# Modulation, weight rounding, attention's divisions and the first transposes of each sublayer, put in another order

**Trace summary.** One profiled execution on the slowest core, in us unless ns is written; L12 is line 12 of the kernel. 1 busy time (PEld: TensorE's weight loads), 2 busy tenths in 40 slices (PEclk: granted clock), 3 DMA queues, 4 the chain that ended last, 5 costly groups with the idle time before them and its releaser, 6 DMA issues. The chain is left out here.

```text
span 1446.5 us, 17140 instructions
## 1 busy us (share of the span) xinstructions
PE 1349.6 (93%) x6555; PEld 1094.9 (76%) x6555; DVE 829.5 (57%) x1393; ACT 553.1 (38%) x770; POOL 37.5 (3%) x45
## 2 busy tenths in 40 slices
PE   2797888889999999997999999999979999999998
PEld 1675666678888888886788888888768888888886
DVE  6748585867777777755566864432554344343445
ACT  5354553463131231336667611132464123132332
POOL 0000000000000000000001310002000000000000
PEclk9988999989999999998999989999999999999999
DMA  9326211636555556422423222203113322333221
GB/s 322 116 65 196 82 59 58 204 98 209 188 175 175 174 194 202 155 88 61 143 84 120 80 73 69 82 30 117 59 59 94 110 88 87 93 101 96 87 87 59
DMA packets 151619, 167.85 MB, mean 116 GB/s; under 512 B 22766, under 2 KB 125052, under 8 KB 151292
## 3 DMA queue, kind: packets, MB, share of 16 engines
q1 hardware_dynamic: 146476, 164.26, 35.0%
q10 hardware_dynamic: 5072, 2.62, 0.6%
HBM read 157.96 MB, written 8.91 MB: 115 GB/s over the span
## 5 line engine op out<-in xcount | busy, mean ns | idle before, releaser
L158 DVE TENSOR_TENSOR w_lo<-w_raw,w_hi 128x2048 fp32r<-128x2048 f32 (+2 forms) x98 | 219.1, 2236 | 172.9 <-ACT w_hi L153 172.9
L153 ACT ACTIVATE w_hi<-w_raw 128x2048 fp32r<-128x2048 f32 (+2 forms) x98 | 182.2, 1859 | 274.2 <-PE bank L165 242.5
L163 PE MATMUL bank<-h_hi_mlp,w_lo 128*128 128x512 f32 x512 | 205.6, 402 | 2.2 <-DVE h_lo_mlp L485 2.2
L163 PE MATMUL bank<-w_hi,mlp_u_lo 128*128 128x512 f32 x512 | 204.3, 399 | 0.0
L165 PE MATMUL bank<-h_hi_mlp,w_hi 128*128 128x512 f32 x512 | 203.1, 397 | 0.0
L164 PE MATMUL bank<-h_lo_mlp,w_hi 128*128 128x512 f32 x512 | 203.0, 397 | 0.0
L165 PE MATMUL bank<-w_hi,mlp_u_hi 128*128 128x512 f32 x512 | 203.0, 396 | 0.0
L164 PE MATMUL bank<-w_lo,mlp_u_hi 128*128 128x512 f32 x512 | 202.9, 396 | 0.0
L297 DVE SCALAR_TENSOR_TENSOR ada_acc<-ada_raw,c_act,ada_acc 128x256 f32<-128x256 f32 x280 | 135.7, 485 | 9.6
L1205 ACT ACTIVATE mlp_relu<-bank 128x512 f32<-128x512 f32 x64 | 38.1, 595 | 220.0 <-PE bank L165 220.0
L163 PEld LDWEIGHTS bank<-h_hi_mlp,w_lo 128*128 128x128 f32 x512 | 96.7, 189 | 25.6 <-DVE h_lo_mlp L485 3.4
(11 more groups left out here) (320 smaller groups left out, 1964.2 us busy)
## 6 DMA issues: line engine op xcount, KB each, us to landing
w_raw<-in_ffn_w SPq DMA_DIRECT2D x64, 1024.0 KB, 5.4
ada_raw<-in_ada_w SPq DMA_DIRECT2D x44, 1024.0 KB, 5.2
w_raw<-in_gdn_w_in SPq DMA_DIRECT2D x16, 1024.0 KB, 6.0
w_raw<-in_mla_w_o SPq DMA_DIRECT2D x4, 1024.0 KB, 7.6
w_raw<-in_gdn_w_o SPq DMA_DIRECT2D x4, 1024.0 KB, 5.0
w_raw<-in_mla_w_in SPq DMA_DIRECT2D x4, 640.0 KB, 7.0
x<-in_x ACTq DMA_DIRECT2D x4, 512.0 KB, 7.7
v_tok<-in_ada_w SPq DMA_DIRECT2D x2, 1024.0 KB, 10.8
```

Of the source, the lines that this page charges most:

```text
L153: act.activation(w_hi[n % 2][:, 0:size[n]], w_raw[n % 2][:, 0:size[n]], ACT.Copy).then_inc(w_hi_ready, 1)
L158: dve.tensor_tensor(w_lo[n % 2][:, 0:size[n]], w_raw[n % 2][:, 0:size[n]], w_hi[n % 2][:, 0:size[n]].bitcast(F32), ALU.subtract).then_inc( ...
L163: pe.matmul(ps, s_lo, m_hi, start=first, stop=False)
```

**Starting point.**

| what | value |
|---|---|
| median of 3 runs (lowest, highest) | 1451.82 us (1446.99, 1452.21) |
| profiled execution: time / span | 1448.29 / 1446.5 us |
| TensorE busy in the span | 1349.6 us (93%) |
| VectorE, ScalarE busy | 829.5 us (57%), 553.1 us (38%) |
| mean granted TensorE clock | 0.971 |

**Task.**

```python
c_act = silu(c)
for i in range(2):
    sh_m, sc_m, gt_m, sh_f, sc_f, gt_f = split(c_act @ ada_w[i] + ada_b[i], 6)
    h = rms_norm(x, sandwich_g[i, 0]) * (1 + sc_m) + sh_m
    y = mla_mixer(h, ...) if i == 0 else gdn_mixer(h, ...)
    x = x + gt_m * rms_norm(y, sandwich_g[i, 1])
    h = rms_norm(x, sandwich_g[i, 2]) * (1 + sc_f) + sh_f
    y = square(relu(h @ ffn_w1[i])) @ ffn_w2[i]
    x = x + gt_f * rms_norm(y, sandwich_g[i, 3])

# in mla_mixer, per head and block of 128 queries
s = (q_nope @ k_nope.T + q_rope @ k_rope.T) * scale
o = softmax(where(mask, s, neg)) @ v
```

**Change tried.**

- The first eight modulation pieces: piece 4 is multiplied by TensorE directly; VectorE's steps on the others are spread between the remainders of the weights and of h; each later reduction on TensorE stands ahead of the six tiles of the odd step, not behind three of them.
- The other pieces of the first layer: three are finished in the up projections, two are multiplied in attention, five in the out projection, the last of which is reduced behind token tile 2 of its last part.
- Attention: peaks are scaled and sums inverted for two items at once, a pair's division comes one pair later, and turning and values one pair later still, with six buffers for the probabilities in place of four.
- Changes of sublayer: the remainder of the next weight piece and the scaling of the tiles go behind the last token tile, three of four tiles are scaled on VectorE, and TensorE turns one to three column blocks of x before the block of instructions ends.

```diff
         ADA_FIRST, PAIRS = 8, 4
         ADA_ORDER = [m for j in range(PAIRS) for m in (j, PAIRS + j)]
 
-        ADA_UP, ADA_ATT = range(8, 12), range(12, 16)
-        ADA_OUT = [[16, 17], [18], [19], []]
-        ADA_REDUCE = {(0, 0): 12, (0, 1): 13, (0, 2): 14, (0, 3): 15, (1, 1): 16, (1, 3): 17, (2, 3): 18, (3, 1): 19}
+        ADA_DVE = [m for m in ADA_ORDER if m != PAIRS]
+
+        UP_STEPS, ADA_UP, ADA_ATT = (4, 4, 4, 4, 12, 12), {2: 8, 4: 9, 5: 10}, range(13, 15)
+        ADA_OUT = [[15, 16], [17], [18, 19], []]
+        ADA_REDUCE = {(0, 0): 11, (0, 1): 12, (0, 2): 13, (0, 3): 14, (1, 1): 15, (1, 3): 16, (2, 1): 17, (3, 1): 18, (3, 2): 19}
         ADA_MLP = 20
         ada_stack = root.enter_context(ExitStack())
...
@@ -236,10 +238,12 @@
             slot = ada_slot(m)
             if m < ADA_FIRST:
 
-                if m % PAIRS == PAIRS - 1:
-                    sp.wait_ge(first_step, KD * (1 + m // PAIRS))
+                if m == PAIRS - 1:
+                    sp.wait_ge(first_step, KD)
+                elif m == 2 * PAIRS - 1:
+                    sp.wait_ge(first_reduced, 1)
             elif m < ADA_FIRST + 2:
-                sp.wait_ge(first_step, KD * (m - 1))
+                sp.wait_ge(first_step, KD * (m - 2))
             else:
                 sp.wait_ge(ada_step, KD * (m - 1 - ADA_FIRST) + KD * 8 * g)
             src = a["ada_w"][layer].rearrange("(k p) n -> p k n", p=P)[
...
@@ -249,21 +253,32 @@
         def ada_slot(m):
             return ADA_ORDER.index(m) % 6 if m < ADA_FIRST else m % 2
 
-        def first_multiply(dve, m):
+        def first_multiply(dve, m, part=range(KD)):
 
             acc, raw = first_acc[m], ada_slots[ada_slot(m)]
-            at = KD * ADA_ORDER.index(m)
-            dve.wait_ge(ada_loaded[ada_slot(m)], 16 if m % PAIRS < PAIRS - 1 else 32)
-            dve.tensor_scalar(acc, raw[:, 0], c_act[:, 0:1], None, ALU.mult).then_inc(first_step, 1)
-            for k in range(1, KD):
-                dve.wait_ge(first_step, at + k)
-                dve.scalar_tensor_tensor(acc, raw[:, k], c_act[:, k:k + 1], acc, ALU.mult, ALU.add).then_inc(first_step, 1)
+            at = KD * ADA_DVE.index(m)
+            for k in part:
+                if k == 0:
+                    dve.wait_ge(ada_loaded[ada_slot(m)], 16 if m % PAIRS < PAIRS - 1 else 32)
+                    dve.tensor_scalar(acc, raw[:, 0], c_act[:, 0:1], None, ALU.mult).then_inc(first_step, 1)
+                else:
+                    dve.wait_ge(first_step, at + k)
+                    dve.scalar_tensor_tensor(acc, raw[:, k], c_act[:, k:k + 1], acc, ALU.mult, ALU.add).then_inc(first_step, 1)
+
+        def first_on_pe(pe):
+            raw = ada_slots[ada_slot(PAIRS)]
+            pe.wait_ge(ada_loaded[ada_slot(PAIRS)], 16)
+            for i in range(2):
+                at = 2 * PAIRS + i
+                for k in range(KD):
+                    pe.matmul(mod_bank[:, at:at + 1], raw[:, k, P * i:P * i + P], c_act[:, k:k + 1],
+                              start=k == 0, stop=k == KD - 1)
 
         def first_reduce(pe, j):
-            pe.wait_ge(first_step, 2 * KD * (j + 1))
+            pe.wait_ge(first_step, KD * (2 * j + 1))
             if j:
                 pe.wait_ge(ada_done, 2 * j)
-            for m in (j, PAIRS + j):
+            for m in (j, PAIRS + j) if j else (0,):
                 for i in range(2):
                     last = pe.matmul(mod_bank[:, 2 * m + i:2 * m + i + 1], first_acc[m][:, P * i:P * i + P], ones[:, 0:1],
...
@@ -387,12 +402,10 @@
                 if t and not last:
                     act.wait_ge(x_new, TT * b + t)
                     root_x(act, b + 1, t - 1)
-                if t == 2 and not last:
-                    scale_x(act, b + 1, 0)
             if not last:
                 act.wait_ge(x_new, TT * b + TT)
                 root_x(act, b + 1, TT - 1)
-                scale_x(act, b + 1, TT - 1)
+                scale_x(act, b + 1, 0)
 
         def scale_x_beside(dve, B, t):
...
@@ -425,26 +438,24 @@
             dve.wait_ge(x_root, TT * B + t + 1)
             dve.reciprocal(col(X_INV, t), col(X_ROOT, t)).then_inc(x_inv, 1)
 
-        def edge_dve(dve, b, output, scaled, last=False):
+        def edge_dve(dve, b, output, scaled, late, last=False):
 
             for t in range(TT):
                 output(t)
                 if t:
                     new_x(dve, b, t - 1)
-                if t == 3 and not last:
-                    inverse_x(dve, b + 1, 1)
-                    scale_x_beside(dve, b + 1, 1)
                 sum_y(dve, b, t)
                 scaled(t)
-                if t == 2 and not last:
-                    inverse_x(dve, b + 1, 0)
                 dve.wait_ge(y_root, TT * b + t + 1)
                 dve.reciprocal(col(Y_INV, t), col(Y_ROOT, t)).then_inc(y_inv, 1)
             new_x(dve, b, TT - 1)
             if not last:
-                inverse_x(dve, b + 1, 2)
-                scale_x_beside(dve, b + 1, 2)
-                inverse_x(dve, b + 1, 3)
+                for t in range(TT):
+                    inverse_x(dve, b + 1, t)
+                    if t:
+                        scale_x_beside(dve, b + 1, t)
+
+                late()
 
 
...
@@ -458,8 +469,19 @@
             last.then_inc(xs_turned, 1)
 
         def turn_ahead(pe, B, k, into):
-            for j in range(0 if k == 0 else k + AHEAD - 1, min(k + AHEAD, KD)):
+            for j in range(turned_early[B] if k == 0 else k + AHEAD - 1, min(k + AHEAD, KD)):
                 turn_x(pe, B, j, into)
+
+
+        turned_early = {1: 3, 2: 1, 3: 3}
+
+        def turn_early(pe, B, into):
+            for t in range(TT):
+                wait_scaled(pe, B, t)
+                for k in range(turned_early[B]):
+                    last = pe.transpose(into[k][:, P * t:P * t + P], y_t[:, t, P * k:P * k + P], ident)
+                    if t == TT - 1:
+                        last.then_inc(xs_turned, 1)
 
         def modulate_h(act, B, l, s, hf, h_hi, into, between=None):
...
@@ -617,15 +642,19 @@
                         pe.wait_ge(w_lo_ready, j + 1)
                         pe.wait_ge(h_lo_ready, k + 1)
                         for t in range(6):
-                            if k % 2 and t == 3:
+                            if k % 2 and t == 0:
                                 first_reduce(pe, j + 1)
                             last = low_product(k, t)
                     last.then_inc(tile_done, 1)
                 turn_x(pe, 0, KD - 1, turn_bank)
                 pe.wait_ge(w_lo_ready, PAIRS)
+                pe.wait_ge(h_lo_ready, KD - 1)
+
+                for t in range(3):
+                    low_product(KD - 2, t)
                 pe.wait_ge(h_lo_ready, KD)
                 for t in range(6):
-                    for k in (KD - 2, KD - 1):
+                    for k in (KD - 2, KD - 1)[t < 3:]:
                         last = low_product(k, t)
                     last.then_inc(tile_done, 1)
                     if t:
...
@@ -784,17 +813,23 @@
                     dve.wait_ge(h_hi_ready, k + 1)
                     dve.tensor_tensor(h_lo[:, k], hf[k % 2][:], h_hi[:, k].bitcast(F32), ALU.subtract).then_inc(h_lo_ready, 1)
 
-                for t in range(TT - 1):
+                for t in range(TT):
+                    first_multiply(dve, 0, range(2 * t, 2 * t + 2))
                     inverse_x(dve, 0, t)
                 for j in range(PAIRS):
-                    first_multiply(dve, j)
-                    if j == 0:
-                        inverse_x(dve, 0, TT - 1)
-                    first_multiply(dve, PAIRS + j)
+                    rest_weights(dve, j)
                     first_finish(dve, j)
-                    rest_weights(dve, j)
+
+                    more = j + 1 < PAIRS
+                    if more:
+                        first_multiply(dve, j + 1, range(3))
                     rest_x(2 * j)
+                    if more:
+                        first_multiply(dve, j + 1, range(3, 6))
                     rest_x(2 * j + 1)
+                    if more:
+                        first_multiply(dve, j + 1, range(6, KD))
+                        first_multiply(dve, PAIRS + j + 1)
                 rest_weights(dve, N_UQ)
                 for t in range(KQ):
...
@@ -820,17 +855,18 @@
                 for n in range(N_UQ, N_WO):
                     if n > N_UQ:
                         rest_weights(dve, n + 1)
+                    at = sum(UP_STEPS[:n - N_UQ])
+                    for step_at in range(at, at + UP_STEPS[n - N_UQ]):
+                        ada_multiply(dve, ADA_FIRST + step_at // KD, part=(step_at % KD,))
                     if n < N_UKV:
                         dve.wait_ge(tile_done, tiles_to[n] + 3)
                         rope_dve(dve, up_bank(n, 2)[:], q_rope[:, n - N_UQ], n - N_UQ + 1)
-                    if n - N_UQ < len(ADA_UP):
-                        ada_multiply(dve, ADA_UP[n - N_UQ])
                     if n == N_UQ:
```

(130 more changed lines are left out.)

**Estimate beforehand.** Where the change acts, TensorE was taken to be short of operands rather than of speed. The terms 5 + 2 + 6 + 4 = 17 us led from 1451.8 to about 1435 us, between 1423 and 1446 us in 8 of 10 cases.

**Outcome.** Change in run time: -0.99%.

The kernel with the change took 1435.81 us (median of 8 runs, 1429.58 to 1443.17), against 1450.68 us for the kernel before (median of 8, 1446.99 to 1452.21): ratio 0.9901, 95% interval 0.9882 to 0.992. The number of runs differs from kernel to kernel because disturbed runs are left out.

A forecast was written before the change was run, and what follows sets the result against it.

The forecast's parts named there:

- 5 ahead of attention: Ahead of attention, waits of 9.7 us for VectorE products and 3.5 us for weight remainders shrink; 5 us won.
- 2 in the projections: In the projections that follow, the products of modulation come in small parts; 2 us won.
- 6 in attention: In attention, about 6 us of the 10.0 us of waits for the turned probabilities go, with what the higher clock gives.
- 4 at the changes of sublayer: At the three changes of sublayer, the two later waits shorten by about 2 us each, the first by 0.
- placing the reduction ahead of the odd step gives some of it back: Ahead of attention, the reduction before all six tiles brings back part of the removed wait; no separate size given.
- a pipeline one pair deeper removes latency: In attention, waits are latency; depth, pairwise reciprocals and 16 fewer VectorE modulation steps remove about 6 us, with the higher clock.
- the later reduction of modulation piece 19 to cancel the gain: At the first change of sublayer, this reduction one token tile later, with VectorE's edge work behind it, leaves 0 us.
- At the later two 2 us each: At the later two changes of sublayer, moving 2.29 us of weight remainder and transposing early win about 2 us each.
- TensorE to be busy without a gap elsewhere: Outside the places where the change acts, TensorE has no gap and nothing changes; 0 us.

**Why the total was met and its terms were not.**

The forecast was 17 us, as 5 ahead of attention, 2 in the projections, 6 in attention and 4 at the changes of sublayer; 14.9 us were measured. The total came out near by luck: terms that were too small and terms that were too large cancelled, as 5.8, 9.9, 1.0 and a loss of 3.0 us were measured. The main cause of the gain is the new distribution of the later modulation pieces over the stages. With that part alone the kernel took 1430.7 us against 1450.9 (ratio 0.9877, interval 0.9834 to 0.9919; four runs, 1428.9 to 1440.7 us), at least as much of a gain as that of the whole change. By its trace it shortens the q, key and value products by 9.9 us and attention by 7.0 us, and lengthens the first change of sublayer by 2.1 us.

**Ahead of attention, forecast 5 us: right in mechanism and in size.** With only the new order of the first eight modulation pieces the kernel took 1445.1 us, 5.8 us less. The wait for the early reductions went from 9.7 to 5.5 us. The nine products ahead of the last wait did their part too: the wait for the remainders of h went from 3.0 to 0.5 us (total, times, longest; before, then after; PE is TensorE, DVE VectorE).

```profile
PE bank L163 <- DVE h_lo_mla L785: 3.0, 3, 2.3
...
PE bank L163 <- DVE h_lo_mla L814: 0.5, 2, 0.4
```

The forecast that placing the reduction ahead of the odd step gives some of it back fits: two of the three waits that are left are 2.7 us long. No run had the reductions in their old place beside the new steps, so what the place costs is not shown.

**Projections, forecast 2 us: the mechanism was right, the term was mis-sized; it measured 9.9 us.** The stretch of q, keys and values went from 63.0 to 53.1 us in the whole change, and to 53.0 or 53.1 us in every kernel with the new distribution. I had counted only the waits for the weight remainders, 3.5 us. There were 8.2 us of waits in the stretch (3.5, and 4.7 in which TensorE stood in front of a reduction until VectorE had worked off whole pieces of eight steps); 2.6 us are left. That is 5.6 us. The other 4.3 us are TensorE's busy time, 53.9 against 49.6 us for the same work: the granted clock there was 0.92 and is now 1.00. (In the four kernels with the new distribution it is 1.00 there, in the four without it 0.89 to 0.92.) So in this stretch the waits that went away gave back three quarters of their length once more as clock. The Trainium skill, "TensorE: Matmul & The Clock Gate", Part 1, has it that "the default state is throttled, and activity releases the throttle"; the stretch agrees, with fewer waits and a clock of 1.00.

**Attention, forecast 6 us: the step that a pipeline one pair deeper removes latency failed.** Attention took 76.0 us after 77.0. The gain that was forecast is there, and comes with the lighter VectorE alone: with the old order of attention and the new distribution of the pieces it took 70.0 us, and 68.3 with the rest of the change as well. The deeper pipeline took it back: with the old order put back the whole kernel took 1427.7 us, 8.1 us less than with the new one. And with only the new order of attention TensorE's wait for the turned probabilities was 11.4 us, where it had been 10.0. The turning of the next pair still waits for the copy of the last one, and on ScalarE that copy still stood behind the next pair's exponentials, which wait for VectorE. Depth moved the turning and the copy by one pair together, so the round trip stayed in the loop. That this copy is the cause is shown: with it moved ahead of the exponentials and nothing else changed, attention took 65.1 us and the kernel 1422.4 us. Of the 10.9 us that attention lost by it, 6.9 were idle time of TensorE and 4.0 its busy time, at a clock of 1.00 in place of 0.93. Whether the copy alone, moved in the old order, would do as well was not run. In the new order the exponentials also start later, since both peaks are scaled at once: from the first mask to the copy, a pair with 512 keys took 3.50 us (168.17 to 171.67), and 2.98 us in the kernel before (189.65 to 192.63). This last point is read from the traces, and no run tried it by itself. By the Trainium skill, "TensorE: Matmul & The Clock Gate", the opening table, ScalarE's queue is a strict FIFO; the trace agrees, since the input of one such copy was ready at 168.35 us, ScalarE was idle, and the copy did not start until 171.67.

**Changes of sublayer, forecast 4 us won: the step failed, and 3.0 us were lost.** The gaps between the last product of a sublayer and the first of the next were 12.6, 11.8 and 10.4 us, and are 15.1, 11.5 and 11.2. At the first I had taken the later reduction of modulation piece 19 to cancel the gain. The direction was right, but there was hardly a gain to cancel: with the new distribution of the pieces alone, and the old order at the changes, the gap grew by 2.1 us, and with the new order alone it shrank by 0.3. At the later two 2 us each were forecast; with the new order alone they measured 11.6 and 11.2 us. The wait for the last tile did shorten there, from 8.4 and 7.0 to 6.6 and 5.5 us. What failed is that the forecast put at nothing what the early transposes delay. They now stand ahead of the block's end, and the factor for the next sublayer (`coef`) waits for that end. Rows picked from the first change of sublayer, in order of time (start, length, what ended the idle time before; PEq is TensorE's sequencer at a block's end), first from the kernel before and then from the changed one:

```profile
292.30 0.17 DVE L479 SCALAR_TENSOR_TENSOR coef<-coef,vec 128x8 f32<-128x8 f32 x1 [1.50 <-PEq L1060]
292.45 2.79 PE L457 MATMUL bank<-const,y 128*128 128x128 f32 x12 [9.30 <-PEq L1060]
295.85 0.80 PE L163 MATMUL bank<-h_hi_mlp,w_lo 128*128 128x512 f32 x1 [0.61 <-DVE h_lo_mlp L485]
...
261.90 0.42 DVE L326 TENSOR_REDUCE ada_sum<-bank 128x2 f32<-128x256 f32 x1 [2.40 <-PE bank L320]
262.44 0.15 DVE L430 TENSOR_TENSOR tok<-tok 128x1 f32<-128x1 f32 x1
...
274.13 2.28 DVE L158 TENSOR_TENSOR w_lo<-w_raw,w_hi 128x2048 fp32r<-128x2048 f32 x1
274.18 2.82 PE L482 MATMUL bank<-const,y 128*128 128x128 f32 x12 [9.52 <-ACT y L395]
277.33 0.17 DVE L501 SCALAR_TENSOR_TENSOR coef<-coef,vec 128x8 f32<-128x8 f32 x1 [0.92 <-PEq L1110]
279.84 0.77 PE L163 MATMUL bank<-h_hi_mlp,w_lo 128*128 128x512 f32 x1 [2.84 <-DVE h_lo_mlp L507]
```

The norm's first sum starts at 262.44 us, right behind the reduction of the late piece. Further down, the factor ran beside the transposes before the change (292.30 and 292.45). Now it starts at 277.33, when the transposes are over (274.18 + 2.82 = 277.00), and TensorE then waits 2.84 us for the first remainder of h. From the first transpose to the first product are 5.66 us in place of 3.40. The third change is alike: 5.67 in place of 3.40 us, which is more than the 1.5 us by which the first wait shortened. The weight remainder is not what holds the factor in these rows: it ends at 276.41 us (274.13 + 2.28), ahead of the transposes. At the second change only one column block is turned early, and there the remainder ends last (659.79 against 658.67 us); 4.99 us stand in place of 3.41. No run moved the transposes or the remainder alone.

**Not forecast.** The prediction took TensorE to be busy without a gap elsewhere, and nothing to change there. The delta rule, which the change leaves alone, has 4.3 us of idle time, and it was 5.0 us faster in the profiled run of the change. That is its clock: TensorE's busy time for the same 2085 matmuls went from 337.1 to 331.8 us, and the idle time did not fall. In the kernels with only the new order of attention, or only that at the changes of sublayer, the same stretch took 346.6 us. The three kernels with most of the change took 336.3 to 338.8 us and the five others 341.2 to 346.6, one trace each, so it is not excluded that what runs ahead of the stretch shifts its clock. The traces show 18.8 us less (1446.5 to 1427.7) where the medians show 14.9. A difference of 5.0 us in this stretch would be enough for that, but what it took in the other runs is not shown.

**What to carry to other kernels.**

A pipeline gets no looser by depth if an in-order engine keeps a short copy behind an operation of the newest item: order each engine's queue by what is ready first, then count the stages. When an engine that is not the bottleneck carries deferred work, spread it in small parts between the operations that others wait for, and price each removed wait with the clock that it may give back. Work moved ahead of a block's end delays whatever the next stage starts at that end, so that has to be moved ahead as well.

**What the runs showed of the hardware.**

The clock falls at short waits, and not each time at the same one. In the kernel before, in the delta rule, TensorE waited once for 1.31 us, as its operations in order of time show:

```profile
841.58 0.40 PE L165 MATMUL bank<-h_hi_gdn,w_hi 128*128 128x512 f32 x1
843.29 0.46 PE L1575 MATMUL bank<-work,inv_t 128*128 128x64 f32 x2 [1.31 <-DVE work L2046]
```

Around that wait, by windows (length; busy time of TensorE, its weight loads, VectorE, ScalarE and GpSimd, with counts; granted clock; DMA share; GB/s):

```profile
840.00:842.00 2.00, 1.98 (x14) 1.50 (x13) 1.93 (x5) 0.00 (x0) 0.01 (x1) 1.00 0.00 0
842.00:844.00 2.00, 0.71 (x5) 0.71 (x5) 2.00 (x5) 0.00 (x0) 1.80 (x1) 0.89 0.01 4
844.00:846.00 2.00, 2.00 (x10) 2.00 (x10) 1.93 (x4) 0.00 (x0) 0.00 (x0) 0.50 0.00 0
...
854.00:856.00 2.00, 2.00 (x18) 1.86 (x16) 0.03 (x1) 0.00 (x0) 0.00 (x0) 1.00 0.00 0
```

The clock went from 1.00 to 0.50 (1.2 GHz) and came back only some 10 us later. The same wait after the change:

```profile
823.00:825.00 2.00, 2.00 (x19) 1.96 (x18) 1.93 (x3) 0.00 (x0) 0.00 (x0) 1.00 0.00 0
825.00:827.00 2.00, 0.69 (x5) 0.25 (x3) 2.00 (x5) 0.00 (x0) 1.47 (x1) 1.00 0.00 0
827.00:829.00 2.00, 2.00 (x16) 1.87 (x17) 1.93 (x4) 0.00 (x0) 0.34 (x1) 1.00 0.00 0
```

TensorE is busy for 0.69 of 2 us here as well, and the clock stayed at 1.00. From trace to trace the delta rule took 336.3 to 346.6 us with the same matmuls. The runs of the changed kernel lie 13.6 us apart, and the mean clock of its fastest and slowest run differs too, 0.977 and 0.965; in which stages the slower runs lost it is not shown. A gain of a few us in one profile is no evidence before the untouched stages have been compared too.
